# Slot indices taken one expert ahead, and a constant loaded from another queue, in a transformer layer's expert stage

**Profiler page.** How to read it: one execution, slowest core, us unless ns; L and a number is a source line. 1 busy time by engine, 2 the same in 40 slices (tenths; PEclk the granted TensorE clock), 3 DMA queues, 4 the chain that set the end, 5 groups by cost and what they waited for, 6 DMA issues and landing times. The chain is left out here.

```text
span 3313.4 us, 67127 instructions
## 1 busy us (share of the span) xinstructions
PE 2964.4 (89%) x26660; PEld 1597.8 (48%) x26660; DVE 750.4 (23%) x2005; ACT 395.6 (12%) x1037; POOL 746.3 (23%) x1567
## 2 busy tenths in 40 slices
PE   7999987998898976848998999999999999999995
PEld 7778777665555543423343343444334343333332
DVE  0121210333433434331111111211111111111112
ACT  0000000222222221101010010110001010000001
POOL 0000000000000000243333333334333333433333
PEclk9888886577857887869999999999999999999998
DMA  7211111000000031135769918325756659775884
GB/s 238 86 43 63 38 45 50 1 1 0 0 0 0 0 101 71 57 134 200 280 243 389 395 23 327 133 64 202 301 176 242 259 181 407 277 292 201 314 312 148
DMA packets 158733, 521.58 MB, mean 157 GB/s; under 512 B 26729, under 2 KB 77321, under 8 KB 125665
## 3 DMA queue, kind: packets, MB, share of 16 engines
q1 hardware_dynamic: 122912, 475.72, 36.5%
q0 software_dynamic: 35024, 41.71, 6.4%
q10 hardware_dynamic: 640, 2.10, 0.3%
HBM read 485.39 MB, written 32.96 MB: 156 GB/s over the span
## 5 line engine op out<-in xcount | busy, mean ns | idle before, releaser
L1406 PE MATMUL psum<-w_ring,xT 128*32 128x512 f32 x9408 | 1064.7, 605 | 0.0
L1406 PEld LDWEIGHTS psum<-w_ring,xT 128*32 128x32 f32 x9408 | 293.7, 111 | 663.8 <-issue 662.9
L1423 PE MATMUL psum<-w_ring,actT 128*32 128x256 f32 x9408 | 534.6, 379 | 0.6 <-ACT actT L1457 0.6
L1423 PEld LDWEIGHTS psum<-w_ring,actT 128*32 128x32 f32 x9408 | 304.6, 110 | 237.4 <-issue 45.7
L1335 POOL TENSOR_TENSOR tick<-zero 128x1 f32<-128x1 f32 x596 | 170.4, 286 | 996.1 <-issue 903.2
L1492 DVE TENSOR_SCALAR glu<-psum 128x256 f32<-128x256 f32 x147 | 62.4, 424 | 1191.8 <-PE psum L1409 1184.4
L1355 POOL DMA_INDIRECT x_rows<-y_out,ids_y x150 | 242.6, 1618 | 50.5 <-issue 50.5
L633 PE MATMUL psum<-kT_all,q_st 128*128 128x512 f32 (+3 forms) x384 | 210.0, 638 | 0.0
L1464 ACT COPY xT<-psum 128x256 f32<-128x256 f32 x148 | 55.1, 373 | 1181.7 <-PE psum L1409 1135.5
L661 PE MATMUL psum<-misc,probT 128*128 128x64 f32 x1056 | 168.7, 313 | 27.4 <-DVE probT L696 19.8
L661 PEld LDWEIGHTS psum<-misc,probT 128*128 128x128 f32 x1056 | 155.5, 226 | 47.4 <-DVE probT L696 33.9
(11 more groups left out here) (228 smaller groups left out, 2604.8 us busy)
## 6 DMA issues: line engine op xcount, KB each, us to landing
w_ring<-in_w_gate_up SPq DMA_DIRECT2D x256, 1024.0 KB, 16.5
w_ring<-in_w_down SPq DMA_DIRECT2D x128, 1024.0 KB, 5.0
ada<-in_w_ada SPq DMA_DIRECT2D x24, 1024.0 KB, 5.2
xt<-in_x SPq DMA_DIRECT2D x8, 512.0 KB, 5.9
w_in_sb<-in_w_in SPq DMA_DIRECT2D x8, 512.0 KB, 5.7
w_out_sb<-in_w_out SPq DMA_DIRECT2D x1, 4096.0 KB, 15.6
x_rows_in<-in_x SPq DMA_DIRECT2D x8, 512.0 KB, 4.6
x_rows<-x SPq DMA_DIRECT2D x8, 512.0 KB, 2.9
```

Source lines behind the costliest of these rows:

```text
L1406: nc.tensor.matmul(psU[j * BLK:(j + 1) * BLK, :], xT[:, i, q * BLK:(q + 1) * BLK], w[:, j * H:(j + 1) * H], start=(k == 0), stop=False)
L1423: nc.tensor.matmul(psO[m * BLK:(m + 1) * BLK, :], actT[:, i, j * BLK:(j + 1) * BLK], w[:, at:at + Q], start=(k == 0), stop=False)
```

**Old kernel.**

- median of 3 runs: 3348.62 us (3289.82 to 3363.02)
- profiled execution: time: 3315.13 us
- profiled execution: span: 3313.4 us
- TensorE clock granted, mean: 0.893 of full; 0.97 to 1.00 in the expert stage after 1500 us
- TensorE busy: 2964.4 us (89%)
- TensorE's wait for gathered rows in the stage's second step: 7.00 us
- GpSimd's wait for the load of gate2 at the stage's start: 5.96 us
- GpSimd idle between gather and row addition, ordinary step: 6.62 us

**Reference program.**

```python
def moe(h, w_router, b_router, w_gu, b_gu, w_dn, b_dn):
    logits = (hf @ w_router + b_router)
    top_logits, top_idx = lax.top_k(logits, TOP_K)          # 4 of 32
    wts = jax.nn.softmax(top_logits, axis=-1)
    ...                                                     # tokens sorted by expert, padded to blocks
    def expert_block(args):
        xb, e = args
        gu = xb @ w_gu[e] + b_gu[e]
        x_glu = jnp.minimum(gu[:, 0::2], SWIGLU_LIMIT)
        x_lin = jnp.clip(gu[:, 1::2], -SWIGLU_LIMIT, SWIGLU_LIMIT)
        act = x_glu * jax.nn.sigmoid(SWIGLU_ALPHA * x_glu) * (x_lin + 1.0)
        return act @ w_dn[e] + b_dn[e]
    ...
    return out.at[tok_sorted].add(y)                        # times the weight; the caller multiplies by gt2
```

**Modification.** The indices of an expert's slots, its weights, and the load of the next list become a function, `take_rows`. It is called for expert 0 ahead of the loop, and for expert e + 1 between the gather and the row addition of expert e's first step. The first step is taken out of the counted loop. The dummy addition, which fills the pipeline, now comes behind the first gather. The four loads of gate2 are issued from ScalarE's queue with a semaphore of their own, on which VectorE waits; GpSimd waits for `quarter` alone.

```diff
         load_rows(0)
         pool.dma_start(quarter[:], k_quarter).then_inc(s_c, 16)
-        for q in range(4):
-            pool.dma_start(gate2[q * BLK:(q + 1) * BLK, :],
-                           mod_d[5 * D + q * Q:5 * D + (q + 1) * Q].rearrange("(a n) -> a n", a=1
-                                                                             ).partition_broadcast(BLK)
-                           ).then_inc(s_c, 16)
...
-        pool.wait_ge(s_c, 80)
+        pool.wait_ge(s_c, 16)
...
         pool.wait_ge(s_y, AHEAD)
-        nc.gpsimd.indirect_dma_start(x1_q, bass.IndirectOffsetOnAxis(ap=ids_y[:], axis=0), y_out[:], None,
-                                     compute_op=ALU.add).then_inc(s_ysc, 16)
...
-        for e in range(E):
+        def take_rows(e):
+
             first = first_of(pool, e)
-            more = more_of(pool, e)
             pool.wait_ge(s_rows, 64 * (e + 1))
...
             pool.wait_ge(s_ids, 2 * e + 2)
             if e + 1 < E:
                 load_rows(e + 1)
-            with pool.Fori(0, more + 1) as i:
-                gather(first + i)
-                add_rows(first + i)
+            return first
+
+        first = take_rows(0)
+        for e in range(E):
+            gather(first)
+            if e == 0:
+                nc.gpsimd.indirect_dma_start(x1_q, bass.IndirectOffsetOnAxis(ap=ids_y[:], axis=0), y_out[:], None,
+                                             compute_op=ALU.add).then_inc(s_ysc, 16)
+            more = more_of(pool, e)
+            after = take_rows(e + 1) if e + 1 < E else None
+            add_rows(first)
+            with pool.Fori(0, more) as i:
+                gather(first + 1 + i)
+                add_rows(first + 1 + i)
+            first = after
...
     @block.scalar
     def _(act):
+        for q in range(4):
+            act.dma_start(gate2[q * BLK:(q + 1) * BLK, :],
+                          mod_d[5 * D + q * Q:5 * D + (q + 1) * Q].rearrange("(a n) -> a n", a=1
+                                                                            ).partition_broadcast(BLK)
+                          ).then_inc(s_g, 16)
...
-        dve.wait_ge(s_c, 80)
+        dve.wait_ge(s_g, 64)
```

More of the change, by code:

```diff
@@ L1243, in experts @@
     psU, psX, psT, psO = bank(0), bank(1), bank(2), bank(3)[:, 0:Q]
-    s_c, s_clear, s_dummy = sem("consts4_loaded"), sem("buffers_cleared"), sem("dummy_ids")
+    s_c, s_g, s_clear = sem("consts4_loaded"), sem("gate2_loaded"), sem("buffers_cleared")
     s_w = [sem(f"w_loaded{c}") for c in range(CHUNKS)]
@@ L1323, in _ @@
         pool.wait_ge(s_clear, 3)
-        pool.wait_ge(s_c, 80)
-        nc.gpsimd.tensor_copy(ids[:, 0:AHEAD], quarter[:, EDGES:EDGES + AHEAD]).then_inc(s_dummy, 1)
-        nc.gpsimd.tensor_copy(ids_y[:], quarter[:, EDGES:EDGES + 1]).then_inc(s_dummy, 1)
-        pool.wait_ge(s_dummy, 2)
+        pool.wait_ge(s_c, 16)
+        nc.gpsimd.tensor_copy(ids[:, 0:AHEAD], quarter[:, EDGES:EDGES + AHEAD]).then_inc(s_clear, 1)
+        nc.gpsimd.tensor_copy(ids_y[:], quarter[:, EDGES:EDGES + 1]).then_inc(s_clear, 1)
+        pool.wait_ge(s_clear, 5)
         pool.wait_ge(s_y, AHEAD)
-        nc.gpsimd.indirect_dma_start(x1_q, bass.IndirectOffsetOnAxis(ap=ids_y[:], axis=0), y_out[:], None,
-                                     compute_op=ALU.add).then_inc(s_ysc, 16)
         def carry_waits(i, n):
```

**Effect.** Change in run time: -1.1%.

| | before | after |
|---|---|---|
| median, 11 runs each | 3303.8 us (3282.2 to 3363.02) | 3264.5 us (3245.2 to 3305.64) |
| ratio, 95% interval | 1 | 0.9886 (0.9853 to 0.9919) |
| profiled execution: time, span | 3315.13, 3313.4 us | 3283.6, 3281.9 us |
| expert stage: first weight issue to the end of the last matmul | 1810.6 us | 1774.1 us |
| its start: first weight issue to the first projection | 33.3 us | 34.4 us |

The kernel is faster by 1.1%, about 38 us, and the interval leaves 1 out. Eight more runs of the kernel before have brought its median down from 3348.62 to 3303.8 us.

What follows compares the result with a forecast made beforehand. The prediction took TensorE to set the expert stage's time, with waits for gathered rows at expert borders. About 50 us of waits, 13 of clock and 4 at the start made 67 us off 3315 to 3349: 3276 us, range 3225 to 3325.

Steps and rivals of the forecast that it cites:

- its likeliest case: Whole kernel: faster by over 2%, chance 0.52, against 0.44 for within 2% and 0.04 for slower.
- the starting point: Whole kernel: the time before the change, taken as 3315 to 3349 us, from which the saving is subtracted.
- the saving: Expert stage: 67 us together, about 2.0%, from border waits (about 50), clock (13) and the stage's start (4).
- TensorE's border waits are GpSimd's doing, and 3.3 us less removes about 50 of 59 us: Expert borders: index work and list load delay the gather; issuing it 3.3 us sooner saves about 50 of 59 us.
- the 32 waits: Expert stage past its first two steps: some 59 us of TensorE's waits for gathered rows, about one per border.
- A shorter wait gives back clock: 13 us: First projections after long border waits: 8.39 us instead of 7.07 at lower clock; some ten such borders, 13 us saved.
- The start gives 4 us: Stage's start: the 6.0 us gate2 wait and dummy addition leave the path, GpSimd waits for a list; 4 us saved.
- The index work hides in GpSimd's idle time, and late lists could hold the row addition: Ordinary steps: GpSimd idles 6.6 us, so the moved 3.3 us should cost nothing; late list loads are the named risk.
- The wait for the second expert's list: Stage's start: GpSimd waits for this list after the change; counted within the 4 us gain, no size of its own.
- The slower case that was named: Expert borders: late list loads hold GpSimd before the row addition, TensorE waits 31 times 4 us; about 3385 us, slower chance 0.04.
- The step that failed: nothing would take the time that the borders give back: Expert stage: unstated assumption; the sum counts the border saving of about 50 us in full, without a term for weights.

**Why the prediction came out as it did.**

The main cause of the gain: at the borders between experts the gather of rows is issued 2.8 us after the row addition instead of 6.2, and TensorE's waits for gathered rows past the stage's first two steps fall from 59.4 to 17.7 us. With the indices taken ahead alone the kernel had a ratio of 0.9842 (0.9775 to 0.9908) and waits of 16.5 us; with the gate2 load and the dummy addition moved alone 0.9994 (0.9960 to 1.0028) and 55.8 us.

The prediction was 3276 us (3225 to 3325), its likeliest case faster by over 2%. Measured: 3264.5 us, inside the range, but faster by 1.1% only. That 3276 came so near is luck, two errors that offset each other: the starting point was too high (a median of 3348.62 from three runs, where 11 give 3303.8), and the saving was put at 67 us where the stage gave 36.5.

- **TensorE's border waits are GpSimd's doing, and 3.3 us less removes about 50 of 59 us.** The mechanism held; 41.7 us went. The reading behind it did not: the 32 waits were taken as about one for each of 31 borders, but 18 were at borders (52.4 us, all but 0.5 of it at 16 of them) and 14 in ordinary steps (6.9 us). That 3.3 us off each border still gives about 50 is luck, since 16 x 3.3 us is 53. The border waits fell to 6.8 us, by 45.6. The waits in ordinary steps, where a gather issued in time lands 7.4 to 8.6 us later, rose by 4.0 to 10.9. With half the weight traffic the same order of work left 0 us.
- **A shorter wait gives back clock: 13 us.** TensorE's busy time in the stage fell by 12.1 us (1709.6 to 1697.5). The size is right by chance: 14 first projections behind border waits, not some ten, had taken 1.1 to 2.7 us longer than 7.07, in all 22.6 us. These are gone, but the projections beside the new waits for weights take 13.8 us longer than elsewhere.
- **The start gives 4 us.** It cost 1.1 us. The wait for the load of the constant gate2 gave way to one of 5.37 us for another constant, `quarter`, still on GpSimd's queue, and the dummy addition behind the first gather holds the next addition, and with it the second gather, which the first projection needs too. The wait for the second expert's list, which the prediction had priced in, was 1.0 us.
- **The index work hides in GpSimd's idle time, and late lists could hold the row addition.** It hides: only that first list was waited for. The slower case that was named, late lists that hold the row addition, did not occur. Its price, 3385 us, keeps the saving of 67 (3315 to 3349 plus 124, less 67, is 3372 to 3406); with the saving given back, as it was said, it would have been 3439 to 3473.
- **The step that failed: nothing would take the time that the borders give back.** The sum had no term for weights, since no matmul waited for them before. But a two-step expert's matmuls take 2 x 11.4 us and its 12.6 MB about 31 us at 406 GB/s, so where small experts follow each other TensorE uses weights up faster than they come, and lives on what the ring of loaded weights holds in advance. The border waits gave the loads time to catch up. Without them TensorE gets to the end of that store and waits 16.0 us. A run shows the exchange: with GpSimd delayed by 2.4 us at every border of the changed kernel, waits for rows rose by 15.4 us, those for weights fell by 12.7, TensorE's busy time by 3.9, and the stage took 1773.9 us against 1774.1. The sum was made from TensorE's waits alone, and left out that the DMA engines were 0.96 busy from 1700 to 1900 us in the kernel before.

Three kernels that shorten the borders in different degrees (indices ahead 1775.0 us, list load alone behind the gather 1775.7, the whole change 1774.1) and the delayed one end within 2 us of each other in this stage: the gain saturates. The loads of weights pin them: 12.0 us apart before a stretch of small experts, they are 2.6 us apart behind it. With half the weight traffic the changed kernel's stage took 1718.4 us, 55.7 less, with no wait for weights at all. Open is why the kernel before with the list load alone behind the gather has a ratio of 0.9952 (0.9917 to 0.9987), where its stage is as short in the trace as the others': the rest of the kernel, the same in all of them, took from 1473 to 1530 us over the eight profiles (span less stage), and a spread of that size can hide it.

**What to carry to other kernels.**

When a wait on one engine is taken away, look for the resource that used that time to catch up: compare, stretch by stretch, what the engine then needs with what the DMA engines deliver (here 12.6 MB in 23 us, 550 GB/s, against 406), and cap the gain there. A gather's wait is its issue plus its landing less the slack of the step, so shortening the issue stops paying once it is inside the slack. Work that is ready early belongs behind the transfer that somebody waits for, not ahead of it.

**What the runs showed of the hardware.**

- An indirect gather of 128 rows of 1 KB on GpSimd's queue landed in 2.9 us in the median with half the weight traffic, 5.5 with all of it, and in up to 8.6 us in the changed kernel and 8.9 in the one with the list load behind the gather. The medians mix stretches: with all the traffic, in the kernel before, it was 2.9 us from 2000 to 2200 us, where the DMA engines were 0.56 busy, and 6.8 from 2700 to 2900, where they were 0.86 busy. In one slice of the stage, 1905 to 1988 us, their share was only 0.13, below the 2 tenths that the text on the profile before gives as the least. The Trainium skill, in "DMA: Bandwidth & Descriptors", section "Queues, rings and completion order", states that each DMA engine takes turns between its queues a whole packet at a time. By that rule a gather's descriptors wait behind weight packets on every engine, and the trace agrees in direction: 94.0% of the engines' time went to the weight queue from 2850 to 2900 us of the changed kernel, and in that kernel with the traffic halved TensorE waited for no gather past the stage's first two steps. How the packets alternated no run here shows.
- TensorE's clock went from 2.4 to 1.2 GHz in the third of three waits of 1.28, 1.10 and 1.96 us with 5 us of matmuls between them: granted 1.00 from 2883.0 to 2884.2 us and 0.50 from 2886 to 2893, and eight first-projection matmuls took 1.07 us and then 1.93.
- The DMA engines of the one core moved 406 GB/s for 50 us, with slices up to 439; 384 GB/s of it (19.22 MB) were weights from HBM.
- A list load of four transfers ahead of a gather on GpSimd's queue changed its landing by 0.4 us at most (7.1 us against 6.7 at the same 16 borders).
